# Nine key tiles of an attention combination in groups of three, three and three in place of four, four and one

## The chip, the cores and the metric

The program runs on one core of one Trainium2 chip. The metric is the device time in microseconds (us); of the kernel before there are three timed runs and one profiled execution. Engines are named as in the profile: PE is TensorE (PEld its weight loads), DVE is VectorE, ACT is ScalarE, POOL is GpSimd, SP is SyncE.

## The reference

One step of a two-layer backbone on 1024 latent tokens and 128 context tokens, model width 1024, inner width 2048. Layer 0 mixes by a Fourier transform, layer 1 by differential attention: 8 heads, each with two queries and two keys of 128 channels and a value of 256. The change is in the attention of the latent tokens, whose keys are their own 1024 and 128 cached ones, 1152 in all:

```python
s = jnp.einsum('bqhcd,bkhcd->cbhqk', qi, k).astype(jnp.float32) * scale
p = jax.nn.softmax(s, axis=-1)
a = (p[0] - lam * p[1]).astype(v.dtype)
return jnp.einsum('bhqk,bkhv->bqhv', a, v)
```

Each head's output is then RMS-normalised, multiplied by a gate and projected out; a gated residual add and a last RMS norm end the step.

## The kernel before, in words

The stages follow one another: modulation and gate, Fourier mixing, output projection 0, the projections of the attention layer, attention, output projection 1. Float32 operands are cut in a high and a low part (fp32r), and a product is three matmuls, high by high, high by low and low by high.

`attention` (L1970) runs 64 steps: 8 heads by 8 blocks of 128 queries. For a step and each half (the two softmaxes) PE makes scores of 128 queries by 1152 keys, in three chunks of 384 with three matmuls each, so nine matmuls per half (`scores`, L2082, matmuls at L2099). DVE takes the negated row maximum over 1152 columns (`maximum`, L2236), ACT the exponential with its sum (`exponential`, L2175). DVE inverts the sums (`weigh`) and makes `a = e0 + ratio * e1` over 1152 columns (`combine`, L2268).

That combination has nine key tiles of 128. PE needs them transposed, so `turn(back, n)` (L2104) transposes the tiles of group n into one bank of PSUM (L2113), ACT casts the bank to `at_hi` (`high_half`, L2184), DVE subtracts to get `at_lo` (`low_half`, L2246), and `apply(back, n)` (L2116) multiplies the group's tiles with the values, three matmuls of 256 columns for each tile (L2132), all 27 summed in one place. `GROUPS` (L2029) lists the tiles of each group, and every one of these functions reads its tiles from it.

Order and waits around the change. There is one bank for the transposes, so `turn(n)` waits until the low half of the group before it is done (L2111), and `apply(n)` until its own is (L2128). The order on each engine is written out by hand, once per step, with `now` the step whose scores are made, `ahead` the next, `back` the one before, `back2` the one before that:

```python
# PE
scores(now, 1); turn(back, 0); scores(ahead, 0, lambda: turn_o(back2)); turn(back, 1)
apply(back, 0); turn(back, 2); apply(back, 1); apply(back, 2)
# ACT
mean_square(back2); normalise(back2); high_half(back, 0); exponential(now, 1)
high_half(back, 1); high_half(back, 2); exponential(ahead, 0)
# DVE
scale_factor(back2); maximum(now, 1); low_half(back, 0); gate(back2); weigh(now)
low_half(back, 1); maximum(ahead, 0); low_half(back, 2); combine(now)
```

`mean_square` waits until the last `apply` of its step is done, `scale_factor` for ACT's root, `turn_o` transposes the normalised output and `gate` multiplies it with the gate. SP loads queries, keys, values and gates of a head two heads ahead.

Of the kernel before, what the change touches and what calls it, by code (L numbers as in the profile page):

```python
# [47 lines left out]
def passes(w_hi, w_lo, x_hi, x_lo):  # L48

    return ((w_hi, x_hi), (w_hi, x_lo), (w_lo, x_hi))  # L50
# [186 lines left out]
def modulated_gate(nc, sh, fold, x_in, cond, w_ada, b_ada, norm_g, lam_in, subln, final_g, ident, w_src, g_d, w_u):  # L237

    with ExitStack() as ctx:
# [66 lines left out]
        PER = DT  # L306
        GROUPS = len(SUM_UNITS) * PER

# [178 lines left out]
        def _(dve):  # L487
# [87 lines left out]
            def fold_tile(d):  # L575

                dve.wait_ge(shifted, d + 1)
                settle()
                h = x[:, d, :]
                signs = ((ALU.add, ALU.subtract), (ALU.subtract, ALU.add))  # L580
                for odd, (sign, other) in enumerate(signs):
                    one, late = first[:, odd, :], rest[:, odd, :]
                    step(dve.tensor_tensor(one[:, 1:256], h[:, 1:256], h[:, 512:767], sign))
                    step(dve.tensor_tensor(one[:, 257:513], h[:, 256:512], h[:, 768:1024], sign))
                    step(dve.tensor_tensor(late[:, 2:65], h[:, 1025:1088], h[:, 1088:1151], sign))
                step(dve.tensor_copy(first[:, 0, 0:257:256], h[:, 0:768:767]))
                step(dve.tensor_copy(rest[:, 0, 1:66:64], h[:, 1024:1152:127]))
                settle()
                step(dve.tensor_copy(first[:, 1, 256:257], first[:, 1, 128:129]))
                step(dve.tensor_copy(rest[:, 0, 0:1], first[:, 0, 128:129]))  # L590
                settle()
                for odd, (sign, other) in enumerate(signs):
                    two = fold.rows(DT * odd + d)
                    up = first[:, odd, :].rearrange("p (a b) -> p a b", b=257)[:, :, 0:P]
                    down = first[:, odd, 1:513].rearrange("p (a b) -> p a b", b=256)[:, :, 255:127:-1]
                    step(dve.tensor_tensor(two[:, 0:256].rearrange("p (a b) -> p a b", b=P), up, down, sign))
                    step(dve.tensor_tensor(two[:, 256:512].rearrange("p (a b) -> p a b", b=P), up, down, other))
                    step(dve.tensor_copy(two[:, 512:578], rest[:, odd, :]))

            for n in range(1, H):  # L600
# [10 lines left out]
                for d in FOLDS[n]:  # L611
                    fold_tile(d)
            dve.wait_ge(summed, GROUPS)
            by_tile = sums[:, :].rearrange("p (j c) -> p j c", c=2)
# [1355 lines left out]
def attention(nc, sh, keys_in, g_d, y_d, ahead):  # L1970
# [8 lines left out]
    with ExitStack() as ctx:  # L1979
# [46 lines left out]

        STEPS = 2 * QT

        GROUPS = [(0, 1, 2, 3), (4, 5, 6, 7), (8,)]  # L2029
        NG = len(GROUPS)  # L2030

        def rotations(eng, rotate):
# [47 lines left out]
        def _(pe):  # L2080
# [22 lines left out]
            def rotate(pair, m_, last):  # L2103
                def turn(at_step, n):  # L2104
# [6 lines left out]
                    pe.wait_ge(at_lo_done, NG * (STEPS * i + m) + n + 1)  # L2111
                    for j, kt in enumerate(GROUPS[n]):
                        mm = pe.transpose(ps[:, TURN, j * P:(j + 1) * P], e[:, m % 2, 0, kt * P:(kt + 1) * P], sh.ident[:, :])  # L2113
                    mm.then_inc(turned, 1)

                def apply(at_step, n):  # L2116
# [11 lines left out]
                    pe.wait_ge(at_lo_done, NG * (STEPS * i + m) + n + 2)  # L2128
                    for kt in GROUPS[n]:
                        for j, (a, x) in enumerate(passes(at_hi[:, kt, :], at_lo[:, kt, :],  # L2130
# [32 lines left out]
        def _(act):  # L2163
# [5 lines left out]
            def rotate(pair, m_, last):  # L2169
# [8 lines left out]
                def high_half(at_step, n):  # L2178
                    if at_step is None:
                        return  # L2180
                    i, m = at_step
                    tiles = GROUPS[n]
                    act.wait_ge(turned, NG * (STEPS * i + m) + n + 1)
# [146 lines left out]
def build(nc, a):  # L2330

    with ExitStack() as ctx:
# [52 lines left out]
        sh.close_stage(nc)  # L2385
        first_y = OutTiles(nc, sh, 1)
        attention(nc, sh, keys_in, tiles(a["g1"]), tiles(a["y1"]), lambda eng: first_y.load(eng, a["y1"], a["w_out1"]))
        sh.close_stage(nc)
        out_project(nc, sh, 1, a["y1"], a["w_out1"], a["x1"], a["x2"], first_y, sh.heads_stored, y_out=a["yT"])
# [154 lines left out]
```

## Time and profile before

| | us |
|---|---|
| timed runs, median of 3 | 2243.01 (2241.97 to 2243.86) |
| profiled execution | 2243.55 |
| its span, first to last instruction | 2241.7 |
| PE busy | 2174.6 |
| DVE busy | 1159.7 |
| ACT busy | 799.3 |

The span is what the trace shows; the execution's own time also holds what lies around it. Attention runs from 1510 us to 2018 us. A busy PE is counted from the start of a matmul to its end, and matmuls overlap, so a short gap between two starts doesn't show as idle time; the waits and the starts in the timeline do show it.

### The profile page before, as it was taken

To read this page: it belongs to the slowest core of one execution; us is meant where nothing else is said; L and a number is where in the kernel's file an instruction comes from. 1 tells how busy PE (TensorE), PEld (TensorE's weight loads), DVE (VectorE), ACT (ScalarE), POOL (GpSimd) and SP (SyncE) were. 2 spreads that over 40 slices of the span, in tenths; PEclk is the share of its full clock that TensorE was granted. 3 is DMA by queue.
4 is the path that set the end of the run, shared out by engine and by line. 5 is a ranking of instruction groups with operands and counts; after the bars stand their busy time and mean duration, and the time that the engine had idled before them with its cause. 6 is when DMAs were issued, how large, how long until landed. Compare 5 with 4: busy or idle time off the path is not lost. (4 is left out here: it accounts for less than half of the span.)

```text
span 2241.7 us, 33473 instructions
## 1 busy us (share of the span) xinstructions
PE 2174.6 (97%) x13671; PEld 2088.0 (93%) x13671; DVE 1159.7 (52%) x1776; ACT 799.3 (36%) x1454; POOL 86.5 (4%) x40
## 2 busy tenths in 40 slices
PE   7999999989998999999999999999999999999997
PEld 3999877989998999999999999999999999989997
DVE  4777464664246444544411122327888888875223
ACT  4511133233123111211312143336666666665110
POOL 0000000000000112211100000000000000000000
PEclk9999999989999999999999999999999999999999
DMA  8455342585243544666622544443444433307332
GB/s 330 137 174 181 121 150 99 216 315 168 69 142 108 150 142 122 190 150 156 159 87 90 206 147 167 165 157 153 160 160 161 152 136 112 132 2 261 116 126 86
DMA packets 124223, 339.24 MB, mean 151 GB/s; under 512 B 14272, under 2 KB 69696, under 8 KB 113856
## 3 DMA queue, kind: packets, MB, share of 16 engines
q1 hardware_dynamic: 124096, 337.46, 44.7%
q8 instruction: 90, 1.47, 0.3%
q14 instruction: 37, 0.30, 0.0%
HBM read 224.12 MB, written 113.25 MB: 150 GB/s over the span
## 5 line engine op out<-in xcount | busy, mean ns | idle before, releaser
L1779 PE MATMUL o_ps<-o_y_hi,o_w 128*128 128x384 f32 x1536 | 395.8, 337 | 15.5 <-DVE o_y_lo L1886 14.1
L1779 PEld LDWEIGHTS o_ps<-o_y_hi,o_w 128*128 128x128 f32 x1536 | 281.0, 190 | 17.0 <-DVE o_y_lo L1886 14.4
L866 PE MATMUL p_ps<-p_h_hi,p_w_hi 128*128 128x384 f32 x1152 | 267.8, 335 | 2.3 <-DVE p_xs L1091 2.3
L866 PE MATMUL p_ps<-p_h_lo,p_w_hi 128*128 128x384 f32 x1152 | 267.5, 335 | 0.0
L866 PE MATMUL p_ps<-p_h_hi,p_w_lo 128*128 128x384 f32 x1152 | 267.4, 335 | 0.0
L1779 PE MATMUL o_ps<-o_y_lo,o_w 128*128 128x384 f32 x768 | 258.7, 337 | 0.0
L866 PEld LDWEIGHTS p_ps<-p_h_hi,p_w_hi 128*128 128x128 f32 x1152 | 206.4, 188 | 2.6 <-issue 2.6
L866 PEld LDWEIGHTS p_ps<-p_h_hi,p_w_lo 128*128 128x128 f32 x1152 | 206.4, 188 | 0.0
L866 PEld LDWEIGHTS p_ps<-p_h_lo,p_w_hi 128*128 128x128 f32 x1152 | 206.4, 188 | 0.0
L2175 ACT ACTIVATE a_e<-a_ps,a_nmax 128x1152 f32<-128x1152 f32 x127 | 155.5, 1224 | 62.6 <-DVE a_nmax L2236 62.6
L2132 PE MATMUL a_ps<-a_v_hi,a_at_hi 128*128 128x256 f32 x576 | 172.9, 300 | 0.0
L2236 DVE TENSOR_REDUCE a_nmax<-a_ps 128x1 f32<-128x1152 f32 x127 | 171.7, 1352 | 0.2 <-PE a_ps L2099 0.2
L898 PE MATMUL p_ps<-p_w_hi,p_h_hi 128*128 128x256 f32 x576 | 164.6, 286 | 0.0
L898 PE MATMUL p_ps<-p_w_lo,p_h_hi 128*128 128x256 f32 x576 | 163.0, 283 | 0.0
L898 PE MATMUL p_ps<-p_w_hi,p_h_lo 128*128 128x256 f32 x576 | 163.0, 283 | 0.0
L2132 PE MATMUL a_ps<-a_v_lo,a_at_hi 128*128 128x256 f32 x576 | 162.5, 282 | 0.0
L2132 PE MATMUL a_ps<-a_v_hi,a_at_lo 128*128 128x256 f32 x576 | 162.2, 282 | 0.0
L1091 DVE SCALAR_TENSOR_TENSOR p_xs<-p_ps,p_cs 128x1152 f32<-128x1152 f32 x64 | 83.7, 1350 | 138.2 <-PE p_ps L866 138.2
L988 ACT CAST p_cut_hi<-p_stage 128x1152 fp32r<-128x1152 f32 x32 | 37.2, 1162 | 328.2 <-POOL p_stage L1139 328.2
L1779 PEld LDWEIGHTS o_ps<-o_y_lo,o_w 128*128 128x128 f32 x768 | 145.9, 190 | 0.0
L1886 DVE TENSOR_TENSOR o_y_lo<-o_y_raw,o_y_hi 128x384 fp32r<-128x384 f32 x96 | 52.1, 555 | 132.3 <-ACT o_y_hi L1833 132.3
L2184 ACT CAST a_at_hi<-a_ps 128x512 fp32r<-128x512 f32 (+1 forms) x192 | 91.7, 477 | 75.7 <-PE a_ps L2113 75.6
(269 smaller groups left out, 4078.1 us busy)
## 6 DMA issues: line engine op xcount, KB each, us to landing
p_w_raw<-w_in_dram SPq DMA_DIRECT2D x32, 1024.0 KB, 6.6
o_y_raw<-y_dram SPq DMA_DIRECT2D x96, 192.0 KB, 3.6
g_wada<-w_ada_dram SPq DMA_DIRECT2D x16, 1024.0 KB, 6.5
f_w_raw<-w_u_dram SPq DMA_DIRECT2D x32, 512.0 KB, 4.4
o_w_raw<-w_out_dram SPq DMA_DIRECT2D x32, 512.0 KB, 4.2
g_dram<-g_stage SPq DMA_DIRECT2D x16, 576.0 KB, 3.2
f_g<-g_dram SPq DMA_DIRECT2D x8, 1152.0 KB, 7.6
y_dram<-f_y SPq DMA_DIRECT2D x8, 1152.0 KB, 5.3
```

The source lines that it names most:

```text
L866: return pe.matmul(ps[:, 4 * b + c, 0:CH], a, x[:, c * CH:(c + 1) * CH], start=(d == 0 and j == 0), stop=(d == DT - 1 and j == 2))
L898: mm = pe.matmul(ps[:, 4 * p + at % 3, 0:UC], a, x, start=(d == 0 and j == 0), stop=(d == DT - 1 and j == 2))
L988: act.copy(cut_hi[:, b, :], stage[:, b, :]).then_inc(cut_hi_done, 1)
L1091: op = dve.scalar_tensor_tensor(split3(xs[:, 2 * b + f, :]), banks(b), SCALE if k["name"] == "q" else 1.0, split3(cs[:, f, :]), ALU.mult, ...
L1779: mm = pe.matmul(ps[:, d, 0:CH], a, m, start=(e == 0 and j == 0), stop=(e == ET - 1 and j == 2))
L1886: dve.tensor_tensor(y_lo[:, e, :], y_raw[:, k % NR, :], y_hi[:, e, :].bitcast(F32), ALU.subtract).then_inc(y_lo_done, 1)
L2132: mm = pe.matmul(ps[:, OB, 0:UC], a, x, start=(kt == 0 and j == 0), stop=(kt == TT - 1 and j == 2))
L2175: act.activation(split3(e[:, m % 2, half, :]), ps[:, 3 * half:3 * half + 3, 0:CH], ACT.Exp, bias=nmax[:, m % 2, half:half + 1], scale=1.0, ...
L2184: act.copy(at_hi[:, tiles[0]:tiles[-1] + 1, :].rearrange("p a b -> p (a b)"), ps[:, TURN, 0:len(tiles) * P]).then_inc(at_hi_done, 1)
L2236: dve.tensor_reduce(nmax[:, m % 2, half:half + 1], ps[:, 3 * half:3 * half + 3, 0:CH], AX.XY, ALU.max, negate=True).then_inc(maxed, 1)
```

## The change

The list of groups is written anew. All nine tiles are still taken in their order, and there are still three groups.

```diff
-        GROUPS = [(0, 1, 2, 3), (4, 5, 6, 7), (8,)]
+        GROUPS = [(0, 1, 2), (3, 4, 5), (6, 7, 8)]
         NG = len(GROUPS)
```

By this list `turn` makes three transposes for every group (before four, four, one), the casts and subtractions are 384 columns wide (before 512, 512, 128), and `apply` makes nine matmuls for every group (before twelve, twelve, three).

## Rows read from the trace of the kernel before

**Rows 1.** The page, first part: busy us (share of the span) and instructions of each engine.

```profile
PE 2174.6 (97%) x13671; PEld 2088.0 (93%) x13671; DVE 1159.7 (52%) x1776; ACT 799.3 (36%) x1454; POOL 86.5 (4%) x40
```

**Rows 2.** Stretches, attention: length, engines busy (instructions), clock, DMA share, GB/s.

```profile
core 0: us, PE busy (x) PEld busy (x) DVE busy (x) ACT busy (x) POOL busy (x), PEclk, DMA share, GB/s
1600.00:1700.00 100.00, 100.00 (x720) 95.20 (x719) 81.28 (x129) 68.66 (x154) 0.00 (x0) 1.00 0.29 108
```

**Rows 3.** Waits of PE's weight loads, 1530 to 2000: us, times, longest.

```profile
PEld a_ps L2113 <- DVE a_at_lo L2246: 10.9, 61, 0.2
```

**Rows 4.** Timeline of one turn on PE: start, us, engine, line, what, count.

```profile
1704.66 0.69 PE L2099 MATMUL a_ps<-a_k_hi,a_q_hi 128*128 128x384 f32 x3
...
1705.71 0.68 PE L2099 MATMUL a_ps<-a_k_hi,a_q_lo 128*128 128x384 f32 x3
...
1708.46 0.64 PE L2113 MATMUL a_ps<-ident,a_e 128*128 128x128 f32 x4
...
1708.85 0.36 PE L2132 MATMUL a_ps<-a_v_hi,a_at_hi 128*128 128x256 f32 x1
...
1710.50 0.33 PE L2113 MATMUL a_ps<-ident,a_e 128*128 128x128 f32 x1
...
1710.58 0.36 PE L2132 MATMUL a_ps<-a_v_hi,a_at_hi 128*128 128x256 f32 x1
...
1710.78 0.28 PE L2132 MATMUL a_ps<-a_v_lo,a_at_hi 128*128 128x256 f32 x1
...
1712.46 0.34 PE L2099 MATMUL a_ps<-a_k_hi,a_q_hi 128*128 128x384 f32 x1
...
1710.49 0.14 PEld L2113 LDWEIGHTS a_ps<-ident,a_e 128*128 128x128 f32 x1 [0.18 <-DVE a_at_lo L2246]
```

**Rows 5.** Timeline of the same turn on DVE.

```profile
1706.43 1.36 DVE L2236 TENSOR_REDUCE a_nmax<-a_ps 128x1 f32<-128x1152 f32 x1
...
1707.70 0.68 DVE L2246 TENSOR_TENSOR a_at_lo<-a_ps,a_at_hi 128x512 fp32r<-128x512 f32 x1
...
1709.75 0.69 DVE L2246 TENSOR_TENSOR a_at_lo<-a_ps,a_at_hi 128x512 fp32r<-128x512 f32 x1
...
1710.36 1.35 DVE L2236 TENSOR_REDUCE a_nmax<-a_ps 128x1 f32<-128x1152 f32 x1
...
1711.62 0.28 DVE L2246 TENSOR_TENSOR a_at_lo<-a_ps,a_at_hi 128x128 fp32r<-128x128 f32 x1
...
1714.10 0.16 DVE L2277 TENSOR_TENSOR a_ofac<-a_orstd,a_linv 128x1 f32<-128x1 f32 x1 [0.87 <-ACT a_orstd L2200]
...
1714.23 1.36 DVE L2236 TENSOR_REDUCE a_nmax<-a_ps 128x1 f32<-128x1152 f32 x1
```

**Rows 6.** Timeline of the same turn on ACT.

```profile
1707.82 1.22 ACT L2175 ACTIVATE a_e<-a_ps,a_nmax 128x1152 f32<-128x1152 f32 x1 [0.36 <-DVE a_nmax L2236]
...
1709.13 0.59 ACT L2184 CAST a_at_hi<-a_ps 128x512 fp32r<-128x512 f32 x1
...
1710.86 0.27 ACT L2184 CAST a_at_hi<-a_ps 128x128 fp32r<-128x128 f32 x1 [1.14 <-PE a_ps L2113]
...
1712.95 0.47 ACT L2194 ACTIVATE a_junk<-a_ps,a_linv 128x256 f32<-128x256 f32 x1
```

**Rows 7.** Groups by shape, whole program: busy us, mean ns, idle before.

```profile
L2184 ACT CAST a_at_hi<-a_ps 128x512 fp32r<-128x512 f32 x128 | 74.6, 583 | 2.5 <-PE a_ps L2113 2.4
...
L2184 ACT CAST a_at_hi<-a_ps 128x128 fp32r<-128x128 f32 x64 | 17.1, 267 | 73.2 <-PE a_ps L2113 73.2
...
L1886 DVE TENSOR_TENSOR o_y_lo<-o_y_raw,o_y_hi 128x384 fp32r<-128x384 f32 x96 | 52.1, 555 | 132.3 <-ACT o_y_hi L1833 132.3
```

**Rows 8.** Stretches as in group 2: the Fourier stage, and attention's start.

```profile
460.00:470.00 10.00, 1.63 (x15) 1.55 (x14) 6.68 (x20) 1.26 (x2) 0.00 (x0) 0.71 1.01 387
...
1509.00:1519.00 10.00, 6.83 (x36) 6.19 (x36) 5.51 (x6) 4.97 (x6) 0.00 (x0) 1.00 0.99 365
```

**Rows 9.** The stage's scores tile, DVE's maxima: ns min/median/max, first and last start.

```profile
L2236 DVE TENSOR_REDUCE a_nmax<-a_ps x127: 1345/1350/1359, 1513.4 to 2002.7; 128x1 f32<-128x1152 f32 x127
```

## The prediction

> **What bounds the kernel now.** I read the busy shares first: PE is busy 97% of the span [rows 1]. The change touches only attention, so the next view is the stretch table: over 1600 to 1700 us PE shows no idle time and the full clock, DVE is busy for 81 us and ACT for 69 [rows 2]. Read alone, this says that PE sets the pace and that regrouping the same tiles costs nothing. The waits say otherwise: the weight loads of the turns (L2113) waited 61 times for DVE's low half, 10.9 us in all, 0.18 us each [rows 3]. Matmuls in flight cover the gap in the busy time, so the share can't show it. The timeline of one turn gives the cause.
>
> I count one turn of the loop from the start of DVE's maximum(now, 1), 1706.43, to the next, 1714.23: 7.80 us [rows 5]. In this period a closed ring of waits runs over three engines:
> maximum(now, 1) at 0; ACT's exponential at 1.39; ACT's high half of group 1 at 2.70 [rows 6]; DVE's low half of group 1 at 3.32, landed at 4.01 [rows 5]; PE's weight load of turn(back, 2) at 4.06, its transpose at 4.07, the first matmul of apply at 4.15 and the second at 4.35; then 14 steps of 0.12 to the first score matmul of the next turn at 6.03; and 1.77 from there to the next maximum (1704.66 to 1706.43: the nine score matmuls end at 1706.39 and DVE starts 0.04 later) [rows 4, 5]. 6.03 + 1.77 = 7.80. So what stands behind the low half of group 1 on PE sets the period: one transpose and fifteen apply matmuls (twelve of group 1, three of group 2). PE's work ahead of it is nearly free.
>
> **The change part by part.** The count of groups stays three, so all semaphore counts, instructions of ACT and DVE, and DMAs stay. The nine transposes and 27 apply matmuls of a turn stay too. What changes is which of them stand behind which cast.
>
> Durations. ACT's cast takes 583 ns for 512 columns and 267 for 128, so on the line between them 478 ns for 384, with 267 and 583 as far ends [rows 7]. DVE's low half takes 0.69 us for 512 [rows 5]; I take the 555 ns of the same operation at 384 columns in the output projection (its operand lies elsewhere); the ends are 0.28 (the 128-column row at 1711.62) and 0.69. Four transposes take 0.39 (1708.46 to 1708.85) and one takes 0.08 [rows 4], so three take 0.29; ends 0.24 and 0.39.
>
> By the Trainium skill (VectorE: DVE Perf Modes, "The TRN2 errata") small tiles pay a fixed cost per instruction and should have at least 512 elements, which speaks against groups of 384. The number of instructions is the same here, and its formula for an fp32 tensor_tensor, (N+151)/0.96, gives an estimate of 557 ns at 384, by which the period would be the one below; the trace has 555 [rows 7].
>
> Group 0: its cast and low half get shorter by 0.10 and 0.13, and turn(back, 1) can start no later. The low half starts at 1.27 [rows 5], lands at 1.82, and PE can load at 1.88; PE itself comes to that turn at 2.03 less the 0.10 of a saved transpose. Hidden. The transposes of turn(back, 1) are over before ACT ends the exponential at 2.70 (four began at 2.03 and last 0.64 [rows 4]); three are earlier still. So the cast of group 1 keeps its start.
>
> Group 1, on the ring: cast 2.70 to 3.18; low half from 3.21, landed at 3.76 against 4.01. Gained: 0.25.
>
> PE: turn(back, 2) can load at 3.81, first transpose at 3.82. PE arrives far earlier, because apply(back, 0) has nine matmuls for twelve (0.36 less) and two transposes went (0.20 less): its wait grows from 0.18 to 0.18 + 0.56 - 0.25 = 0.5 us. That alone moves nothing, but three transposes follow it now, so the first apply matmul starts at 4.11, the second at 4.31, and the nine of group 1 would be through at 5.27.
>
> Group 2, the new wait. DVE's queue is fixed: low half 1, maximum(ahead, 0), low half 2. The maximum starts 0.61 behind a 0.69 low half [rows 5], so 0.08 before its end: at 3.21 + 0.475 = 3.69. Low half 2 starts 1.26 behind it (1710.36 to 1711.62), at 4.95. ACT must have cast group 2 by then: three transposes from 3.82 end at about 4.37 (one lasts 0.33, four 0.64), the cast starts 0.03 later (1710.83 to 1710.86 [rows 4, 6]) and ends at 4.88, low half possible at 4.91. It makes it by 0.04, a narrow margin. Low half 2 lands at 4.95 + 0.555 = 5.50, in place of 5.47 before; the difference is what waits for it. Before, apply(back, 2) came at 5.67 (three matmuls ahead of 6.03), 0.2 behind the landing. Now it comes at 5.27 and must wait until 5.56: the wait of L2128, new, 0.29 us. Nine matmuls stand behind it in place of three.
>
> From 5.56: the second matmul 0.20 later (the refill behind a stall, as 1710.58 to 1710.78 [rows 4]), seven more steps of 0.12 and one to the score matmul: 5.56 + 0.20 + 8 x 0.12 = 6.72. Plus 1.77: 8.49 us for the period, 0.69 more. Check on the other input of the maximum, scale_factor: its chain takes 1.15 from ACT's square (1712.95) to DVE's factor (1714.10), and 0.13 more to the maximum [rows 5, 6]. The last apply matmul ends at about 6.88, so the maximum could start at 8.2. Not binding, though before it tied with the scores.
>
> Number of turns: the 127 maxima of L2236 [rows 9] are 64 of half 1, one per step, and 63 of half 0 (the very first has another line): 64 steps, 62 whole periods with a combination of the step before in them. The last turn has no maximum(ahead, 0) but pays for a later combine and again behind the loop, for the last combination, nine matmuls behind the last low half; I count both together as one period more. 63 x 0.69 = 43.5 us. Nothing outside attention moves: the loads of a head have 8 periods of time, which get longer.
>
> The profiled execution took 2243.55 (span 2241.7 and 1.85 around it), 0.5 above the median of the runs, 2243.01. 2243.55 + 43.5 = 2287.0 for such an execution, 2286.5 against the median.
>
> **The rivals.**
> A, the forecast: 2286.5. For it: the ring reproduces 7.80 exactly. Against it: two durations at 384 columns and the 0.04 margin of the cast. With 0.1 us either way in the period, 2280 to 2293. Chance 0.74.
>
> B, low half 2 isn't late: only the ring over low half 1 grows. From 4.31, 16 steps of 0.12 to the last of 18 apply matmuls and one to the scores: 6.35, plus 1.77 is 8.12, 0.32 more, 20 us: 2263. It decides from the point at which low half 2 lands 0.29 earlier, which would take a maximum of 1.0 us in place of 1.35. Nothing in the rows says so. Chance 0.07.
>
> C, the cast of group 2 lands late, with wakes longer than I count: 0.1 to 0.25 us more per turn, 6 to 16 us: 2293 to 2302. For it: the 0.04 margin. Chance 0.09.
>
> D, faster: the wait of L2111 ahead of turn(back, 2) vanishes, because cast and low half are shorter, and PE's own work becomes the period: 7.80 - 0.18 = 7.62, times 63 is 11 us less, 2231.7. The point from which it decides: low half 1 must land before PE arrives, at 3.88 - 0.56 = 3.3, and low half 2 by 5.0; the rows give 3.76 and 5.50. It would need the exponential, not only the casts, to be half a microsecond earlier. Chance 0.05. Nearly the same time as before, by partial hiding: 0.02.
>
> E, the clock. PE gets two stalls per turn, 0.8 us of 8.5. The clock fell where PE was busy 1.6 of 10 us (0.71 granted), and it stayed at 1.00 where PE was busy for 6.8 of 10 at the start of attention [rows 8], so I expect it to hold. If a tenth of the turns ran at 1.2 GHz in place of 2.4, their 7.6 us of matmuls would take twice as long: 6 x 7.6 = 46 us more, 2332. Chance 0.03. The Trainium skill (TensorE: Matmul & The Clock Gate, "A second HAM failure mode") tells of a kernel whose short idles between groups of matmuls made the clock swing; by that rule E would be the case, and the rows so far are against it.
>
> That the change doesn't do what it says can be left out: every user of the groups takes its tiles from the list, and the first and last tile are still 0 and 8.
>
> **How the numbers follow.** Likeliest: 2286.5. The range 2268 to 2298 leaves out B, D, E and the end of C, under 2 in 10. A measurement here tells 0.2%, 4.5 us, from no change: faster 0.05, same 0.02, slower 0.93.
>
> **What would show it.** The maximum of half 1 every 8.49 us; a wait of apply's weight load for DVE's low half (L2246), 0.3 us or so, which no row of before has; the wait of turn(back, 2) at about 0.5; low half 2 starting right behind maximum(ahead, 0); PE no longer at 100 of 100; clock 1.00. A period of 8.12 shows B, idle DVE ahead of low half 2 shows C, 7.62 shows D. I am wrong in the main step if a later low half 2 doesn't delay the scores behind it.

## The result: slower by 1.8%, and the profile after

The changed kernel takes 2281.23 us (median of 4, 2279.97 to 2285.32) against 2242.68 for the kernel before (median of 4). The ratio is 1.0176, with a 95% interval of 1.0163 to 1.0188: 38.5 us more. The forecast was 2286.5, 43.5 more, with a range of 2268 to 2298. The profiled execution took 2281.75 with a span of 2279.9, which is 38.2 above the span of before.

The busy shares of the page barely moved; with the same instructions PE even shows 20 us more busy time than before.

```profile
PE 2195.0 (96%) x13671; PEld 2093.3 (92%) x13671; DVE 1155.9 (51%) x1776; ACT 806.0 (35%) x1454; POOL 86.5 (4%) x40
```

The same 100 us as in [rows 2], again length, busy time of each engine (instructions), clock, DMA share and GB/s:

```profile
1600.00:1700.00 100.00, 96.40 (x668) 89.18 (x666) 74.66 (x120) 65.63 (x144) 0.00 (x0) 1.00 0.32 120
```

PE has idle time now, 3.6 us of 100, and it got through 668 matmuls in place of 720. The clock stayed at 1.00. ACT and DVE both did less in the same time. Nobody is fully busy: the time went into waits.

Waits over 1530 to 2035 us (engine, line, waited for: us in total, times, longest). First PE's weight loads, to be read against [rows 3]:

```profile
PEld a_ps L2113 <- DVE a_at_lo L2246: 23.5, 60, 0.4
PEld a_ps L2132 <- DVE a_at_lo L2246: 18.8, 60, 0.3
```

then DVE:

```profile
DVE a_nmax L2236 <- PE a_ps L2099: 15.0, 60, 0.3
```

Three things stand there. The wait of `turn` for the low half grew from 10.9 us in 61 waits to 23.5 in 60, from 0.18 to 0.39 each. `apply` has a wait of its own (L2132, 18.8 us, 0.31 each), which no row of before had. And DVE's maximum now waits for the scores, 0.25 each, where before the scores and the factor came together.

One turn on PE, from the last low half to the next maximum (compare [rows 4]):

```profile
1705.97 0.55 PE L2113 MATMUL a_ps<-ident,a_e 128*128 128x128 f32 x3 [0.20 <-DVE a_at_lo L2246]
1706.28 0.36 PE L2132 MATMUL a_ps<-a_v_hi,a_at_hi 128*128 128x256 f32 x1
...
1707.31 0.28 PE L2132 MATMUL a_ps<-a_v_hi,a_at_lo 128*128 128x256 f32 x1
1707.70 0.39 PE L2132 MATMUL a_ps<-a_v_hi,a_at_hi 128*128 128x256 f32 x1
1707.92 0.28 PE L2132 MATMUL a_ps<-a_v_lo,a_at_hi 128*128 128x256 f32 x1
...
1708.88 0.69 PE L2099 MATMUL a_ps<-a_k_hi,a_q_hi 128*128 128x384 f32 x3
```

```profile
1705.97 0.31 PEld L2113 LDWEIGHTS a_ps<-ident,a_e 128*128 128x128 f32 x3 [0.40 <-DVE a_at_lo L2246]
...
1707.70 0.19 PEld L2132 LDWEIGHTS a_ps<-a_v_hi,a_at_hi 128*128 128x128 f32 x1 [0.32 <-DVE a_at_lo L2246]
```

and on DVE and ACT (compare [rows 5, 6]):

```profile
1702.24 1.36 DVE L2236 TENSOR_REDUCE a_nmax<-a_ps 128x1 f32<-128x1152 f32 x1 [0.25 <-PE a_ps L2099]
1703.52 0.55 DVE L2246 TENSOR_TENSOR a_at_lo<-a_ps,a_at_hi 128x384 fp32r<-128x384 f32 x1
...
1705.37 0.55 DVE L2246 TENSOR_TENSOR a_at_lo<-a_ps,a_at_hi 128x384 fp32r<-128x384 f32 x1
1705.84 1.35 DVE L2236 TENSOR_REDUCE a_nmax<-a_ps 128x1 f32<-128x1152 f32 x1
1707.10 0.55 DVE L2246 TENSOR_TENSOR a_at_lo<-a_ps,a_at_hi 128x384 fp32r<-128x384 f32 x1
...
1710.24 0.16 DVE L2277 TENSOR_TENSOR a_ofac<-a_orstd,a_linv 128x1 f32<-128x1 f32 x1 [1.27 <-ACT a_orstd L2200]
1710.65 1.36 DVE L2236 TENSOR_REDUCE a_nmax<-a_ps 128x1 f32<-128x1152 f32 x1 [0.25 <-PE a_ps L2099]
```

```profile
1703.63 1.23 ACT L2175 ACTIVATE a_e<-a_ps,a_nmax 128x1152 f32<-128x1152 f32 x1 [0.58 <-DVE a_nmax L2236]
...
1704.85 0.47 ACT L2184 CAST a_at_hi<-a_ps 128x384 fp32r<-128x384 f32 x1
1706.56 0.48 ACT L2184 CAST a_at_hi<-a_ps 128x384 fp32r<-128x384 f32 x1 [1.24 <-PE a_ps L2113]
```

Count from the maximum at 1702.24. The exponential starts at 1.39, cast 1 at 2.61, low half 1 at 3.13, maximum(ahead, 0) at 3.60, low half 2 at 4.86; it is done at 5.41 ("lands" here as in the prediction: start plus duration). PE loads the first weights of apply(back, 2) at 5.46 and stands at the scores at 6.64, and the next maximum comes 1.77 later at 8.41. The gap between 1707.31 and 1707.70, where matmuls otherwise come every 0.12, is the stall for low half 2. Before, nothing waited there: the twelve matmuls of apply(back, 1) covered that low half, and only three stood behind it.

The period grew by 0.61, which over 63 turns is 38.4 us, against 38.2 in the span. That the two agree so closely is partly chance, as the parts show. The maxima of the trace of after:

```profile
L2236 DVE TENSOR_REDUCE a_nmax<-a_ps x127: 1344/1349/1359, 1511.7 to 2038.3; 128x1 f32<-128x1152 f32 x127
```

from first to last that is 526.6 us, against 489.3 in [rows 9]: 37.3 more. From the last maximum to the last apply matmul it took 15.1 us, before 13.2: 1.9 more. The first maximum starts 1.7 us earlier in this trace, and what follows the stage takes 0.6 more. The 1.9 are not the ring alone. A stretch in that last combination:

```profile
2049.00:2053.00 4.00, 4.00 (x23) 3.86 (x22) 1.11 (x2) 0.52 (x2) 0.00 (x0) 0.57 0.00 0
```

The granted clock fell there from its higher level, 2.4 GHz, to the lower one for most of the stretch, and matmuls of 256 columns came every 0.21 us in place of 0.12. In the 4 us before it PE was busy for 2.09 us, at 1.00. In the kernel before, the last combination (2012 to 2016) ran at 1.00. The 27 apply matmuls of it took 5.13 us from first to last start, against 3.48; less 0.2 for two more transposes, some 1.4 us are the clock's, by my estimate.

### The profile page after: what moved, and what is told of

It is laid out like the page before. It is cut to its first block and busy times, and to the rows that moved or that the text cites. A ratio compares the mean times of both kernels' runs of the same rounds, so it can differ in the third digit from the quotient of the medians.

```text
span 2279.9 us, 33473 instructions
## 1 busy us (share of the span) xinstructions
PE 2195.0 (96%) x13671; PEld 2093.3 (92%) x13671; DVE 1155.9 (51%) x1776; ACT 806.0 (35%) x1454; POOL 86.5 (4%) x40
## 5 line engine op out<-in xcount | busy, mean ns | idle before, releaser
L2132 PE MATMUL a_ps<-a_v_hi,a_at_hi 128*128 128x256 f32 x576 | 180.9, 314 | 6.9
L2132 PE MATMUL a_ps<-a_v_lo,a_at_hi 128*128 128x256 f32 x576 | 163.0, 283 | 0.0
L2132 PE MATMUL a_ps<-a_v_hi,a_at_lo 128*128 128x256 f32 x576 | 162.6, 282 | 0.0
L2132 PEld LDWEIGHTS a_ps<-a_v_hi,a_at_hi 128*128 128x128 f32 x576 | 109.5, 190 | 21.2 <-DVE a_at_lo L2246 19.8
L2184 ACT CAST a_at_hi<-a_ps 128x384 fp32r<-128x384 f32 x192 | 91.7, 477 | 85.8 <-PE a_ps L2113 81.6
```

The source lines that it names most:

```text
L2132: mm = pe.matmul(ps[:, OB, 0:UC], a, x, start=(kt == 0 and j == 0), stop=(kt == TT - 1 and j == 2))
L2184: act.copy(at_hi[:, tiles[0]:tiles[-1] + 1, :].rearrange("p a b -> p (a b)"), ps[:, TURN, 0:len(tiles) * P]).then_inc(at_hi_done, 1)
```

## The experiments

Every ratio is against the kernel before, run on the same chip alongside it, and the theory T is the ring as told above. Each diff is against the changed kernel, except where the text says "the kernel before". Times are medians; a period lies between two starts of maximum(now, 1) in the trace, or of maximum(ahead, 0) where that is said.

**Other sizes, four, three, two.** This keeps fifteen apply matmuls behind low half 1, as in the kernel before, and makes group 2 one tile larger than there.

```diff
-        GROUPS = [(0, 1, 2), (3, 4, 5), (6, 7, 8)]
+        GROUPS = [(0, 1, 2, 3), (4, 5, 6), (7, 8)]
```

> Groups of four, three and two. Theory T (the ring closes through low half 2: maximum(now, 1), exponential, cast 1, low half 1, maximum(ahead, 0), low half 2, apply(back, 2), scores): low half 1 lands at 3.68 and would let PE reach apply(back, 2) at 5.08, but low half 2 starts at 4.86, lands at 5.28, PE goes on at 5.33; then 0.22 + 4 x 0.12 + 0.12 to the scores and 1.77: period 7.92 against 7.80 of before, about 2250. Rival B (only low half 1 and the number of apply matmuls behind it count, here fifteen as before): the shorter cast and low half pay off, PE's own 7.62 per turn binds, 2231. T also expects a wait of L2132's weight load for DVE's low half of some 0.25 us per turn, B expects none.

Measured: 2253.05, ratio 1.0041 (1.0027 to 1.0056), slower. B's 2231 is out by far; T's 2250 is 3 us low. From the first maximum to the last there are 7.6 us more than before, so some 2 of the 9.5 lie outside that stretch. The trace, waits of the weight loads over 1550 to 1990, then DVE's timeline:

```profile
PEld a_ps L2132 <- DVE a_at_lo L2246: 11.0, 55, 0.2
```

```profile
1701.41 1.36 DVE L2236 TENSOR_REDUCE a_nmax<-a_ps 128x1 f32<-128x1152 f32 x1 [0.27 <-PE a_ps L2099]
...
1709.34 1.36 DVE L2236 TENSOR_REDUCE a_nmax<-a_ps 128x1 f32<-128x1152 f32 x1 [0.27 <-PE a_ps L2099]
```

The period is 7.93, and the only wait left on PE is that for the last low half, 0.20 us a turn. `turn` no longer waits at all. So the last low half sets the period by itself when the wait ahead of `turn(back, 2)` is gone.

**Three, four, two.** Eighteen matmuls behind low half 1, as in the changed kernel, and a smaller last group.

```diff
-        GROUPS = [(0, 1, 2), (3, 4, 5), (6, 7, 8)]
+        GROUPS = [(0, 1, 2), (3, 4, 5, 6), (7, 8)]
```

> Groups of three, four and two. Eighteen apply matmuls stand behind low half 1, as with three, three, three, but the last group has six instead of nine. T: low half 2 lands at 5.51 and PE comes to apply(back, 2) at 5.67 by itself, so the wait of L2132 is gone; 4.35 + 16 x 0.12 + 0.12 + 1.77 = 8.16 per period, 0.36 more than before, 22.7 us: 2265. If the last wait of the three, three, three kernel cost nothing (rival B), this kernel would be no faster than that one, 2281 or more, since its low half 1 lands 0.2 later.

Measured: 2266.61, ratio 1.0104 (1.0088 to 1.0121).

```profile
PEld a_ps L2113 <- DVE a_at_lo L2246: 30.2, 54, 0.6
```

```profile
1702.13 1.35 DVE L2236 TENSOR_REDUCE a_nmax<-a_ps 128x1 f32<-128x1152 f32 x1
...
1710.27 1.35 DVE L2236 TENSOR_REDUCE a_nmax<-a_ps 128x1 f32<-128x1152 f32 x1
```

These two maxima are those of half 0, one period apart: 8.14. The wait of L2132 is gone, and the kernel is 15 us faster than three, three, three although its low half 1 comes later. How the 38 us divide can be estimated from the starts above: without the last wait the changed kernel would go from its low half 1, landed at 3.68, to the scores at 6.28, a period of 8.05. So 0.36 of the 0.61, 23 us, is the late last low half, and 0.25, some 15 us, is what three more apply matmuls and two more transposes behind low half 1 cost beyond what the narrower cast and subtraction give. This division is an estimate, and no run measures the two parts by themselves.

**A shorter maximum(ahead, 0).** It reads 384 of its 1152 columns. The exponential of half 0 takes a constant shift and a scale of 0.01 in its place, so that half's softmax isn't the reference's.

```diff
-                    dve.tensor_reduce(nmax[:, m % 2, half:half + 1], ps[:, 3 * half:3 * half + 3, 0:CH], AX.XY, ALU.max, negate=True).then_inc(maxed, 1)
+                    width = 3 if half else 1
+                    dve.tensor_reduce(nmax[:, m % 2, half:half + 1], ps[:, 3 * half:3 * half + width, 0:CH], AX.XY, ALU.max, negate=True).then_inc(maxed, 1)
...
```

> Three, three, three, with maximum(ahead, 0) over 384 of its 1152 columns, about 0.55 us for 1.35; the exponential of half 0 takes a constant as its shift and a scale of 0.01, so that half's softmax is not the reference's. T, with the second way to low half 2 (low half 1, turn(back, 2), cast 2, low half 2, all in a row): transposes end at 4.28, cast at 4.80, low half 2 starts at 4.83 in place of 4.86, so the period falls by 0.03 only: about 2279, the same within the measurement. Rival (rival B as I put it before the result, by which a maximum of 1.0 us frees low half 2): the wait at apply(back, 2) goes and the period falls from 8.41 to about 8.03: 2257.

Measured: 2279.98, ratio 1.0165 (1.0148 to 1.0182); the changed kernel has 1.0176 (1.0163 to 1.0188). No difference that the intervals can tell. DVE's timeline:

```profile
1701.16 1.36 DVE L2237 TENSOR_REDUCE a_nmax<-a_ps 128x1 f32<-128x1152 f32 x1 [0.25 <-PE a_ps L2099]
...
1704.29 0.55 DVE L2247 TENSOR_TENSOR a_at_lo<-a_ps,a_at_hi 128x384 fp32r<-128x384 f32 x1
1704.75 0.55 DVE L2237 TENSOR_REDUCE a_nmax<-a_ps 128x1 f32<-128x384 f32 x1
1705.98 0.56 DVE L2247 TENSOR_TENSOR a_at_lo<-a_ps,a_at_hi 128x384 fp32r<-128x384 f32 x1 [0.69 <-ACT a_at_hi L2184]
...
1709.54 1.36 DVE L2237 TENSOR_REDUCE a_nmax<-a_ps 128x1 f32<-128x1152 f32 x1 [0.25 <-PE a_ps L2099]
```

The maximum takes 0.55 in place of 1.35, and DVE then stands idle for 0.69 us, waiting for the cast of group 2. Low half 2 starts at 4.82 instead of 4.86, and the period is 8.38. So the maximum alone isn't to blame: the way through `turn(back, 2)`, three transposes, and the cast is just as long. This refutes the condition that I had put for rival B.

**An ACT instruction of 128 columns, on the ring and off it.** The first is placed between exponential and cast 1, the second ahead of cast 0; both in the changed kernel.

```diff
+        filler = sb("filler", [P, 4, P])
...
                 exponential(now, 1)
+                act.activation(filler[:, m_ % 4, :], sh.ones[:, :], ACT.Exp, scale=-0.5)
                 high_half(back, 1)
```

> Three, three, three, plus one ACT instruction of 128 columns (about 0.31 us, 0.22 with the overlap of its neighbour) between the exponential and cast 1. T: it stands on the ring, each turn grows by 0.2 to 0.3 us, 14 to 19 us in all: 2295 to 2300. Rival R (the loss is refills of PE behind its stalls and more turns of its queue, while ACT, busy two thirds of the time, has room): no change, 2281.

> Three, three, three, with the same ACT instruction of 128 columns (0.2 to 0.3 us) one place earlier, ahead of cast 0. ACT stands idle for 0.58 us ahead of the exponential there, so T expects no change (2281, within 0.2%): the same work off the ring. If ACT's total work is what counts, it costs as much as in the other place, 14 us or more.

Measured: on the ring 2293.76, ratio 1.0223 (1.0206 to 1.024); off it 2283.83, ratio 1.0184 (1.0168 to 1.0199), whose interval overlaps that of the changed kernel. The 2293.76 lies 1 us below the range that T gave (2295 to 2300), and 12.5 above the changed kernel. The starts of the maximum of half 1 with the instruction on the ring:

```profile
1699.85 1.36 DVE L2238 TENSOR_REDUCE a_nmax<-a_ps 128x1 f32<-128x1152 f32 x1 [0.25 <-PE a_ps L2100]
...
1708.45 1.36 DVE L2238 TENSOR_REDUCE a_nmax<-a_ps 128x1 f32<-128x1152 f32 x1 [0.25 <-PE a_ps L2100]
```

and off it:

```profile
1703.60 1.36 DVE L2238 TENSOR_REDUCE a_nmax<-a_ps 128x1 f32<-128x1152 f32 x1 [0.25 <-PE a_ps L2100]
...
1712.00 1.36 DVE L2238 TENSOR_REDUCE a_nmax<-a_ps 128x1 f32<-128x1152 f32 x1 [0.25 <-PE a_ps L2100]
```

8.60 against 8.40. The same 0.30 us of ACT cost 0.19 per turn in one place and nothing that the period shows in the other. ACT is busy for 66 of 100 us, yet it is on the ring.

**The same instruction in the kernel before.**

> The kernel before (four, four, one), plus the ACT instruction of 128 columns between the exponential and cast 1. My prediction took cast 1 to start at the exponential's end: then each turn grows by the whole 0.22 or more, 14 us: 2257 and up. The trace of after says that it could have started 0.09 earlier, and that the four transposes of turn(back, 1) held it: then only 0.22 less 0.09 shows, 0.13 per turn, 8 us: 2251.

Measured: 2250.11, ratio 1.0033 (1.002 to 1.0047), 7 us: the second of the two forecasts (2251), and not the first (2257 and up).

```profile
1699.42 1.36 DVE L2238 TENSOR_REDUCE a_nmax<-a_ps 128x1 f32<-128x1152 f32 x1
...
1707.30 1.36 DVE L2238 TENSOR_REDUCE a_nmax<-a_ps 128x1 f32<-128x1152 f32 x1
```

The period is 7.88, so 0.08 more against 0.19 in the changed kernel. In the kernel before, cast 1 had 0.1 us of slack on ACT; it was held by PE's four transposes of `turn(back, 1)`, which began at 1708.46 and took 0.64 to 1709.10, just before the cast at 1709.13 [rows 4, 6].

**One score matmul moved ahead.** The first of the nine matmuls of scores(now, 1) goes one turn forward, into the place where PE waits for low half 1.

```diff
+            def first_pass(at_step):
...
+                pe.wait_ge(expd, 2 * (STEPS * i + m) + 2)
+                pe.matmul(ps[:, 3, 0:CH], q[s][0][:, 1, t * P:(t + 1) * P], k[s][0][:, 1, 0:CH], start=True, stop=False)
...
-                    for c in range(NCH):
+                    for c in range(1 if half == 1 and j == 0 else 0, NCH):
...
                 apply(back, 0)
+                first_pass(ahead)
                 turn(back, 2)
```

> Three, three, three, with the first of the nine matmuls of scores(now, 1) issued one turn earlier, between apply(back, 0) and turn(back, 2), where PE waits 0.4 us for low half 1. T: eight in place of nine score matmuls stand behind the last low half, the ring gets 0.17 shorter, 8.24 in place of 8.41, 10.7 us: about 2270.5. Rival (PE's total work sets the time): the same matmuls in another order, 2281.

> The kernel before with the same move. PE waits 0.18 us for low half 1 there, which one score matmul of 0.17 fills. T: the period falls from 7.80 to about 7.63 (PE's own work), 10.7 us: 2232, faster than both kernels. The way over maximum(now, 1), low half 0 and turn(back, 1), and that over the square and the factor to the maximum (1.48 from the first score matmul of a turn, against 1.60 for the scores then) must stay hidden; if the latter binds the gain is smaller. Rival: no change, 2242.7.

Measured: in the changed kernel 2271.52, ratio 1.013 (1.0115 to 1.0146), as T has it (2270.5); the same work of PE, 10 us less.

```profile
1700.23 1.36 DVE L2248 TENSOR_REDUCE a_nmax<-a_ps 128x1 f32<-128x1152 f32 x1
...
1708.47 1.36 DVE L2248 TENSOR_REDUCE a_nmax<-a_ps 128x1 f32<-128x1152 f32 x1
```

The period is 8.24, what the ring gives. In the kernel before 2240.44, ratio 0.999 (0.9981 to 0.9999): a quarter of the gain that I expected. Its timeline on PE's weight loads and on DVE:

```profile
1708.46 0.42 PEld L2123 LDWEIGHTS a_ps<-ident,a_e 128*128 128x128 f32 x4 [0.26 <-DVE a_at_lo L2258]
```

```profile
1698.72 1.35 DVE L2248 TENSOR_REDUCE a_nmax<-a_ps 128x1 f32<-128x1152 f32 x1
...
1706.38 0.16 DVE L2289 TENSOR_TENSOR a_ofac<-a_orstd,a_linv 128x1 f32<-128x1 f32 x1 [0.87 <-ACT a_orstd L2212]
1706.46 1.35 DVE L2248 TENSOR_REDUCE a_nmax<-a_ps 128x1 f32<-128x1152 f32 x1
1707.73 0.68 DVE L2258 TENSOR_TENSOR a_at_lo<-a_ps,a_at_hi 128x512 fp32r<-128x512 f32 x1
```

The wait moved (57 times over 1550 to 1990, 0.24 us each). It is no longer at `turn(back, 2)` but at `turn(back, 1)` (four weight loads at 1708.46), for low half 0, which stands behind the maximum, which stands behind the factor at 1706.38. The period is 7.74. My expectation named this way ("if the latter binds the gain is smaller") but priced it only from the scores, not from ACT's exponential(ahead, 0) ahead of the square.

**Without the logarithm.** To see whether that second ring holds the 7.74, its chain is cut by 0.33 us, in the kernel before with the moved matmul and in the kernel before alone. The output's scale isn't the reference's then.

```diff
-                    act.activation(olog[:, s:s + 1], osum[:, s:s + 1], ACT.Ln, bias=sh.eps[:, 0:1],
-                                   scale=1.0 / UC).then_inc(logged, 1)
-                    act.wait_ge(logged, n)
-                    act.activation(orstd[:, s:s + 1], olog[:, s:s + 1], ACT.Exp, scale=-0.5).then_inc(rooted, 1)
+                    act.activation(orstd[:, s:s + 1], osum[:, s:s + 1], ACT.Exp, scale=-0.5).then_inc(rooted, 1)
```

> The kernel with four, four, one and the score matmul moved ahead, without the logarithm in the normalisation (the factor is taken from the sum of squares directly, so the output's scale is not the reference's). Its trace has a second ring that PE's scores are not in: low half 1, maximum(ahead, 0), exponential(ahead, 0), square, logarithm, root, factor, maximum(now, 1), low half 0, turn(back, 1), cast 1, low half 1: 0.61 + 1.38 + 1.21 + 1.15 + 0.08 + 1.27 + 0.73 + 0.70 + 0.62 = 7.75. If that ring binds, 0.33 less in it frees the maximum until the scores hold it, 0.12 earlier; the period falls from 7.74 to about 7.63, 7 us: about 2233. Rival (the move gained little because PE's queue pays for the extra change of weights and bank): no change against the kernel with the logarithm, 2240.5.

> The kernel before without the logarithm. Before, the factor and the scores of half 1 reach the maximum within 0.05 us of each other, and low half 1 holds PE at turn(back, 2). The scores then still hold the maximum: no change, 2243 (0 to 3 us less). If the ring through the square and the logarithm alone made 7.80 before, this falls as much as the other kernel does, 7 us or more.

Measured: with the moved matmul 2231.47, ratio 0.9945 (0.9932 to 0.9959); alone 2242.78, ratio 0.9998 (0.9989 to 1.0007). Each edit alone gives 2.5 and nothing, both together 12 us.

```profile
1701.86 1.36 DVE L2245 TENSOR_REDUCE a_nmax<-a_ps 128x1 f32<-128x1152 f32 x1
...
1709.48 1.36 DVE L2245 TENSOR_REDUCE a_nmax<-a_ps 128x1 f32<-128x1152 f32 x1
```

A period of 7.62, PE's own work (7.80 less the stall of 0.18), and no wait of a weight load left. Two rings of almost the same length had to be cut at once.

**A version with nothing left out.** The kernel before with the moved matmul, and the factor is multiplied on ACT, so DVE's maximum has nothing of the normalisation in front of it.

```diff
...
+                    act.wait_ge(rooted, n)
+                    act.activation(ofac[:, s:s + 1], orstd[:, s:s + 1], ACT.Identity,
+                                   scale=linv[:, s, 0:1]).then_inc(factor, 1)
...
-                scale_factor(back2)
                 maximum(now, 1)
```

> Four, four, one with the score matmul moved ahead, and the factor (root times inverse sum, 128x1) multiplied on ACT in place of DVE, so that DVE's maximum(now, 1) stands behind nothing but the scores and the combine. Nothing is left out. T: the maximum comes when the scores are there, 0.12 earlier, as without the logarithm; the normalised output comes about 0.1 later on ACT, whose cast 0 had 0.2 in hand. About 2233 (2231 to 2237), faster than the kernel before by some 10 us. Rival: ACT's longer row now holds cast 0 and low half 0, and the period stays at 7.74: 2240.

Measured: 2238.46, ratio 0.998 (0.9971 to 0.9989). Faster than both kernels, by 4.4 us over the one before, but not the 10 that T gave; my rival was mostly right. Against the moved matmul alone (0.999, 0.9981 to 0.9999) the intervals overlap, so what the edit on ACT itself gives isn't shown.

```profile
1699.42 0.59 ACT L2196 CAST a_at_hi<-a_ps 128x512 fp32r<-128x512 f32 x1
...
1704.39 0.29 ACT L2214 ACTIVATE a_ofac<-a_orstd,a_linv 128x1 f32<-128x1 f32 x1
1704.71 0.48 ACT L2222 ACTIVATE a_on<-a_ps,a_ofac 128x256 f32<-128x256 f32 x1
1705.09 0.58 ACT L2196 CAST a_at_hi<-a_ps 128x512 fp32r<-128x512 f32 x1
1705.73 1.22 ACT L2187 ACTIVATE a_e<-a_ps,a_nmax 128x1152 f32<-128x1152 f32 x1
...
1707.14 0.59 ACT L2196 CAST a_at_hi<-a_ps 128x512 fp32r<-128x512 f32 x1
```

```profile
1704.33 1.36 DVE L2251 TENSOR_REDUCE a_nmax<-a_ps 128x1 f32<-128x1152 f32 x1 [0.82 <-PE a_ps L2109]
1705.70 0.69 DVE L2261 TENSOR_TENSOR a_at_lo<-a_ps,a_at_hi 128x512 fp32r<-128x512 f32 x1
```

```profile
1706.44 0.42 PEld L2123 LDWEIGHTS a_ps<-ident,a_e 128*128 128x128 f32 x4 [0.22 <-DVE a_at_lo L2261]
```

The maximum waits for the scores alone now. But ACT's row from the square to cast 0 has become a chain without a gap. Cast 0 ends at 1705.67 and low half 0 starts at 1705.70; behind the maximum alone it would have started at 1705.60, as it comes 1.27 behind it in the kernel before [rows 5]. PE waits for it at `turn(back, 1)`, its four transposes end at 1707.11, and cast 1 at 1707.14 is 7.72 after the one before it (1699.42). ACT's row ahead of cast 0 took the place of DVE's factor.

## Why the prediction was right, and where it was off

**The bound.** Right in its main part: not PE's work but the low halves set the period. 7.80 was reproduced by the ring over maximum, exponential, cast 1 and low half 1, but that ring had 0.1 us of slack at cast 1. The added ACT instruction shows the slack: 0.08 per turn in the kernel before and 0.19 in the changed one. What closed without slack, by the rows, was `turn(back, 1)`, cast 1, low half 1, `turn(back, 2)`, and PE's own row back to `turn(back, 1)`, where no wait stands. A way from the maximum over low half 0 to the same transposes was nearly as tight: low half 0 was done at 1708.38, 0.08 before they began. That way is part of the second ring, which the moved matmul brought out.

**Group 0, hidden.** Right: low half 0 starts at 1.28, and no wait for it stands among the waits of PE.

**Cast 1 keeps its start at 2.70.** This is the step that failed, and it is nearly the whole difference in the period. I wrote that the transposes of `turn(back, 1)` were over before the exponential's end, by 0.03; in fact they ended at 2.67 and the cast at 2.70 waited for them, while the exponential's main part ended at 2.61 [rows 6]. With three transposes the cast starts at 2.61. All that comes after is 0.08 to 0.09 early: low half 1 at 3.13 (forecast 3.21), low half 2 at 4.86 (4.95) and landed at 5.41 (5.50), the period 8.41 (8.49). 63 x 0.08 = 5 us is the gap between 43.5 and 38.5. That it fits so well has some luck in it: the one period more that I put down for the last turn and the last combination (0.69 us) measured 1.9 from the last maximum to the last apply matmul, most of it the clock, and an earlier start of the stage, 1.7 us, made up for it.

**Durations.** Right: the cast of 384 columns took 477 ns (forecast 478), the low half 548 (555), three transposes to the first apply matmul 0.31 (0.29). The Trainium skill (VectorE: DVE Perf Modes, "The TRN2 errata") gives 557 as an estimate by its formula, 9 ns above what this trace has with one operand in PSUM. Its advice of 512 elements or more rests on a fixed cost for each instruction, and the count of instructions was the same here.

**The two waits.** Right: 0.40 for `turn(back, 2)` (forecast 0.5; the 0.09 that cast 1 came early is the difference) and 0.31 for the new one at L2132 (0.29). That the second costs time, the sizes four, three, two and three, four, two show: with the first wait gone the period is 7.93, with the second gone it falls from 8.41 to 8.14.

**The refill of 0.20.** I read 1710.58 to 1710.78 as the price of a stall. The same 0.20 stands at 1708.85 to 1709.05, behind four transposes without a wait, so those rows show the change from transposes to apply. The number held all the same: behind the stall at L2132, with no transposes ahead, it is 0.22.

**The margin of 0.04 at cast 2.** Right, and more important than I made it: the cast ends at 1707.04 and low half 2 starts at 1707.10. That tie is why rival B's condition (a maximum of 1.0 us would do) was wrong; with 0.55 us the period fell by 0.03 only.

**The clock.** PE stalled twice in each turn, and the granted clock was 1.00 (2.4 GHz) over 1530 to 2035, so rival E's slow turns didn't come. By the rule of the Trainium skill (TensorE: Matmul & The Clock Gate, "A second HAM failure mode") short idles between groups of matmuls could have made it swing; stalls of 0.3 to 0.4 us in 8.4 did not. The fall to 0.57 in the last combination was behind the loop and cost some 1.4 us once, by the estimate above.

**The other rivals.** B had no wait at L2132 and a period of 8.12; the trace has the wait and 8.41. C (a late cast) would show DVE idle ahead of low half 2, and it isn't. D had the wait at `turn(back, 2)` vanish; it doubled.

## What to carry to other kernels

A busy share of 100% doesn't say that an engine sets the pace: follow one period from a start to the same start, and add up the ring of waits until it closes at the measured period. Then look for a second ring within a tenth of a microsecond; if the numbers tie, the one that you found may not be the one that binds, and cutting one alone gives next to nothing. When work is split for a pipeline over several engines, put little behind the last hand-over: here three matmuls behind it were free, and nine cost some 23 us of 2243, by the estimate above.

## What the hardware showed beyond that

Behind the stall at L2132 the stream of matmuls needs 0.22 us to its second matmul (1707.70 to 1707.92) where the pace is 0.12, so this stall costs 0.1 on top of the wait itself. With four, three, two it is the same (1706.74 to 1706.96). An ACT instruction of 128 columns that takes 0.30 us lengthened the ring by 0.19: neighbours on ACT overlap, and in that trace cast 1 starts at 1702.65, 0.20 behind the start of the added instruction at 1702.45. The granted clock can fall in the middle of a burst: in the last combination PE was busy for all of 4 us, with the clock at 0.57, after 4 us in which it was busy for 2.09.
